# ScalarE rounds the first chunk of h before the third tile's weights, and VectorE takes these weights' low part one chunk earlier

## The diff under test

ScalarE rounds the first chunk of h at each of the six norms before it rounds the third split tile's weights, and the other seven chunks after them. VectorE's low part of block 0 of these weights stands behind the third scaled chunk and no longer behind the fourth; this holds at the four norms ahead of an MLP (the attention mixers have a function of their own, `queries`, which keeps it behind the fourth).

```diff
-        def norm_round(act, n):
+        def norm_round(act, n, key):
 
             for c in range(DC):
                 wait_h(act, n, c)
                 act.activation(x_high[:, c, :], hT[:, c, :], ACT.Copy).then_inc(sem("h_rounded"), 1)
+                if c == 0:
+                    ahead(round_weights, act, key)
...
         def second_pair(dve, L):
 
             def then(c):
-                if c == 3:
+                if c == 2:
                     ahead(rest_of_weights, dve, (L, "up", 0), 0)
             return then
...
                 if splits_h(n):
-                    ahead(round_weights, act, (L, "i", 0))
-                    norm_round(act, n)
+                    norm_round(act, n, (L, "i", 0))
                 [dsa_act, rwkv_act, s5_act][L % 3](act, L)
                 norm_root(act, norm_index(L, 1))
-                ahead(round_weights, act, (L, "up", 0))
-                norm_round(act, norm_index(L, 1))
+                norm_round(act, norm_index(L, 1), (L, "up", 0))
                 mlp_act(act, L)
```

## The computation

```python
def rms_norm(x, g):
    y = x32 * lax.rsqrt(jnp.mean(x32 * x32, axis=-1, keepdims=True) + EPS)
    return (y * g.astype(jnp.float32)).astype(x.dtype)

for i in range(DEPTH):
    h = rms_norm(x, norm_mix[i])
    x = x + mixer(h)                      # dsa_mixer, rwkv7_mixer or s5_mixer
    h = rms_norm(x, norm_ffn[i])
    x = x + conv_ffn(h, ffn_w_up[i], ffn_conv_w[i], ffn_conv_b[i], ffn_w_down[i])

def conv_ffn(h, w_up, conv_w, conv_b, w_down):
    u = h @ w_up                          # 1024 -> 5632
    ...
    return (jax.nn.silu(gate) * val) @ w_down
```

## Baseline

| | us |
|---|---|
| median of 3 runs | 1556.94 |
| lowest, highest | 1554.65, 1564.16 |
| the profiled execution's own time | 1560.63 |
| its span | 1558.9 |
| TensorE matmul busy | 1436.8 (92%) |
| VectorE busy | 1099.2 (71%) |
| ScalarE busy | 772.5 (50%) |
| GpSimd busy | 585.2 (38%) |

### One profiled run, no edit

One profiled execution on the slowest core, in us unless ns is written; L12 is line 12 of the kernel. 1 busy time (PEld: TensorE's weight loads), 2 busy tenths in 40 slices (PEclk: granted clock), 3 DMA queues, 4 the chain that ended last, 5 costly groups with the idle time before them and its releaser, 6 DMA issues.

```text
span 1558.9 us, 32946 instructions
## 1 busy us (share of the span) xinstructions
PE 1436.8 (92%) x13742; PEld 1346.4 (86%) x13742; DVE 1099.2 (71%) x1635; ACT 772.5 (50%) x1229; POOL 585.2 (38%) x319
## 2 busy tenths in 40 slices
PE   6989999999999889999997547999999898999998
PEld 6988999988887778999987447999989798999988
DVE  6696787734585466887698995697854498588752
ACT  4457575642251335666632204566554357565642
POOL 5222365541005103485540002455554132255553
PEclk9999999999999999999999768999999899999999
DMA  5542455552443002475551002555555343445553
GB/s 161 163 136 93 143 179 181 182 196 82 135 136 108 4 4 83 150 231 180 165 187 36 1 1 91 181 162 189 182 178 168 116 131 107 135 163 189 179 179 101
DMA packets 212054, 210.10 MB, mean 135 GB/s; under 512 B 12098, under 2 KB 211058, under 8 KB 211922
## 3 DMA queue, kind: packets, MB, share of 16 engines
q1 hardware_dynamic: 210784, 206.65, 41.2%
q0 software_dynamic: 800, 1.46, 0.5%
q10 hardware_dynamic: 338, 0.10, 0.0%
HBM read 207.15 MB, written 1.05 MB: 134 GB/s over the span
## 4 chain that ended last, share of the span: by engine, by line
PE 73%; DVE 22%; ACT 3%; issue 2%; DMA 0%; ACTq 0%; DVEq 0%; SPq 0%
PE psum L405 16%; PE psum L407 15%; PE psum L406 15%; PE psum L758 6%; PE psum L551 5%; DVE work L2418 4%; PE psum L760 3%; DVE w_low L388 3%; DVE x_low L505 2%; DVE work L500 1%; DVE work L1252 1%; ACT w_high L380 1%; DVE work L1264 1%; PE psum L1620 1%; PE psum L1634 1%
## 5 line engine op out<-in xcount | busy, mean ns | idle before, releaser
L388 POOL TENSOR_TENSOR w_low<-ring,w_high 128x1024 fp32r<-128x1024 f32 (+1 forms) x185 | 454.3, 2456 | 836.0 <-ACT w_high L380 791.4
L405 PE MATMUL psum<-x_high,w_high 128*128 128x256 f32 x1856 | 532.9, 287 | 12.9 <-DVE w_low L388 9.5
L407 PE MATMUL psum<-x_high,w_low 128*128 128x256 f32 x1856 | 527.8, 284 | 0.0
L406 PE MATMUL psum<-x_low,w_high 128*128 128x256 f32 x1856 | 527.7, 284 | 0.0
L380 ACT ACTIVATE w_high<-ring 128x1024 fp32r<-128x1024 f32 (+1 forms) x368 | 376.8, 1037 | 224.1 <-PE psum L407 132.6
L388 DVE TENSOR_TENSOR w_low<-ring,w_high 128x1024 fp32r<-128x1024 f32 x183 | 302.3, 1652 | 154.3 <-ACT w_high L380 153.2
L405 PEld LDWEIGHTS psum<-x_high,w_high 128*128 128x128 f32 x1856 | 358.8, 193 | 18.6 <-issue 13.9
L406 PEld LDWEIGHTS psum<-x_low,w_high 128*128 128x128 f32 x1856 | 358.9, 193 | 1.0 <-issue 1.0
L407 PEld LDWEIGHTS psum<-x_high,w_low 128*128 128x128 f32 x1856 | 358.8, 193 | 0.0
L758 PE MATMUL psum<-inner,w_high 128*128 128x512 f32 x528 | 186.6, 398 | 1.6 <-DVE w_low L388 1.6
L869 DVE SCALAR_TENSOR_TENSOR work<-psum,par,work 128x255 f32<-128x255 f32 (+1 forms) x352 | 144.6, 472 | 46.7 <-ACT work L790 46.5
(11 more groups left out here) (322 smaller groups left out, 2141.3 us busy)
## 6 DMA issues: line engine op xcount, KB each, us to landing
ring<-in_ffn_w_up_dram SPq DMA_DIRECT2D x88, 1024.0 KB, 5.1
ring<-in_ffn_w_down_dram SPq DMA_DIRECT2D x32, 1024.0 KB, 5.0
ring<-in_dsa_w_in_dram SPq DMA_DIRECT2D x28, 1024.0 KB, 5.2
ring<-in_ffn_w_down_dram SPq DMA_DIRECT2D x16, 768.0 KB, 4.3
ring<-in_rwkv_w_rkv_dram SPq DMA_DIRECT2D x12, 1024.0 KB, 5.0
ring<-in_dsa_w_out_dram SPq DMA_DIRECT2D x8, 1024.0 KB, 5.0
ring<-in_s_w_glu_dram SPq DMA_DIRECT2D x8, 1024.0 KB, 5.6
ring<-in_rwkv_w_out_dram SPq DMA_DIRECT2D x4, 1024.0 KB, 5.0
```

The source lines that it names most:

```text
L388: eng.tensor_tensor(low, raw, high.bitcast(F32), ALU.subtract).then_inc(sem("w_split", b), 1)
L405: pe.matmul(out_, lhs[0], rhs[0], start=start, stop=False, skip_group_check=True)
L406: pe.matmul(out_, lhs[0], rhs[1], start=False, stop=False, skip_group_check=True)
L407: return pe.matmul(out_, lhs[1], rhs[0], start=False, stop=stop, skip_group_check=True)
```

## Measured

New time over old: 0.997, so close to no change.

| | before | after |
|---|---|---|
| median of 20 runs, us | 1560.21 | 1555.76 |
| lowest to highest, us | 1554.65 to 1564.16 | 1549.30 to 1558.47 |
| ratio | | 0.997, 95% interval 0.9959 to 0.9981 |
| profiled execution's time, us | 1560.63 | 1553.80 |
| its span, us | 1558.9 | 1552.1 |

The medians differ by 4.45 us. By the ratio's interval the gain lies between 3.0 and 6.4 us.

The account below looks back on a forecast made before the run. TensorE was taken to bound the kernel, waiting on VectorE; 4.7 to 5.0 us from four MLP norms plus 0.1 to 0.2 at each attention norm gave 1556.9 - 5.1 = 1551.8 us, range 1548.0 to 1556.0.

Parts of the forecast that it names:

- The way to the other side: At all six norms: VectorE and GpSimd collide twice, GpSimd's low part ends last, TensorE starts 0.5 us later; 1560 us.

## Review

### Why the prediction was right

The prediction said 1551.8 us, 5.1 us less than before, with a range of 1548.0 to 1556.0. Measured were 1555.76 us, 4.45 us less than the 1560.21 before, and a ratio of 0.997 (0.9959 to 0.9981). The main cause of the gain: at each of the four MLP norms VectorE used to stand still for 1.74 us until the first chunk of h was rounded. It now works in that time, and so finishes the low parts (what rounding leaves over) of the third and of the fourth weight tile earlier. TensorE starts the fourth tile 1.22 to 1.23 us earlier (in layer 1, 14.70 us after the norm's root, ScalarE's square root, and 15.93 before). The four MLP stages, each from its norm's root to the next, got 4.89 us shorter together.

- The size: a gain of 5.1 us was forecast, and the medians differ by 4.45. The level was 4 us off, 3.3 of them because the forecast started from a median of 1556.94 us, of three runs, while twenty runs of the kernel before have 1560.21; so 1555.76 lies only 0.24 us inside the upper end of the range. The interval of the ratio leaves anything from 3.0 to 6.4 us.
- What bounds the kernel at the norm, TensorE waiting for VectorE's low part of the third tile's weights: right. The wait (printed as 1.16 or 1.17 us) is gone at all four MLPs.
- The order of events. Forecast for layer 0: the first low part of h done by 185.3, VectorE's low part of the weights from 185.8 to 187.05, GpSimd from 186.85 until 189.3 to 189.5, the second low part of h done near 189.7. The trace: 185.27, 185.79 to 187.02, 186.79 to 189.28, 189.56. These steps of VectorE and GpSimd held. TensorE's start of the third tile was mis-sized: 190.24 was forecast, the old start of 191.41 less the printed wait of 1.17, and it was 190.01. The norm's root comes 0.09 us earlier in this trace, and the printed wait leaves out 0.16 us (see the last section).
- GpSimd's subtraction as what stretches a low part of h from 0.4 to over 2.4 us: right, and shown. With that subtraction cut to 16 columns the operation took 0.42 us at the MLP norm, and 2.43 us at layer 3's attention norm, where the subtraction was whole, and the four MLP stages were 7.58 us shorter with the old order. In both orders VectorE comes free 0.28 us after GpSimd's subtraction ends (189.01 before, 189.56 after, in layer 0); with the change VectorE has by then also done the weights' low part and one more chunk. The Trainium skill has the rule on its page "SBUF — State Buffer", section "Who interferes with whom": a VectorE instruction with two inputs in SBUF contends with a GpSimd instruction that reads SBUF, and the one that comes second waits. The traces agree in both directions: 2.51 us for a low part that starts behind GpSimd's, and 2.49 instead of 2.40 us for GpSimd's when VectorE is 1 us into its own. The page also says that a VectorE instruction with at most one input in SBUF, outside the modes that use both ports, doesn't contend. The trace agrees: of the two tensors that VectorE's convolution steps read, one lies in PSUM, and they keep a spacing of 0.40 us (3.21 / 8) beside GpSimd's subtraction; all 352 of them in the kernel after took 0.465 to 0.485 us. The timeline after at layer 0's fourth tile, VectorE and GpSimd. GpSimd's 3.08 us are a wait in part: VectorE's low part ends at 196.13, and GpSimd 2.26 us after that, the same 2.26 us as at the third tile (187.02 to 189.28).

```profile
194.91 1.22 DVE L388 TENSOR_TENSOR w_low<-ring,w_high 128x1024 fp32r<-128x1024 f32 x1
...
195.31 3.08 POOL L388 TENSOR_TENSOR w_low<-ring,w_high 128x1024 fp32r<-128x1024 f32 x1 [6.04 <-ACT w_high L380]
...
196.18 3.21 DVE L871 SCALAR_TENSOR_TENSOR work<-psum,par,work 128x255 f32<-128x255 f32 x8
```

- That the third tile's wait of 1.17 us is gained, and nothing is given back at the fourth tile: right in the sum, wrong in both details, which nearly cancel. In layer 1, taking the third tile's wait away brings TensorE 1.40 us ahead (1.33 at the first matmul and 0.07 at the second, which had followed it by 0.19 instead of 0.12 us). VectorE's low part for the fourth tile comes 1.22 us earlier, so the wait there grows from 0.18 to 0.35 us and the stage keeps 1.23. So what a stage gains is set by how much earlier VectorE does the fourth tile's low part, a shift that the forecast had as about 1.2 us. That the printed wait of 1.17 us comes so near to it is luck.
- What the forecast left unsaid is that both edits are needed. With ScalarE's new order alone (the first chunk of h rounded before the weights), VectorE pauses 1.38 us for the second rounded chunk instead of 1.74 us for the first, still meets GpSimd, and the MLP stages together got only 0.74 us shorter, the whole kernel not measurably faster (ratio 1.0009, 1.0000 to 1.0018). With VectorE's new order alone (the weights' low part behind the third scaled chunk) the wait at the third tile fell to 0.43 us, that at the fourth rose to 0.92, and the kernel took the same time (ratio 1.0000, 0.9989 to 1.0010). Only together does VectorE do the weights' low part in the time in which it used to stand still, so that what GpSimd holds up afterwards is a part of h for which TensorE isn't waiting yet.
- The attention norms, a gain of 0.1 to 0.2 us each by an earlier start of the tile that is multiplied unsplit: right at layer 3, where it starts 0.18 us earlier (13.10 us after the root, before 13.28), and not borne out at layer 0 (13.49 us after, 13.38 before; the kernels of the experiments lie between 13.12 and 14.37, the old order at both ends). At layer 0 the low part of h doesn't meet GpSimd's subtraction even in the kernel before: that ends at 23.39, the first low part starts at 25.52 and takes 0.43 us, so there was nothing to gain by it. Layer 3's whole attention stage differs by 1.6 us between the two profiles, but it was as short with the old order kept at its norm (163.59 us, before 165.04): those 1.6 us are not the new order's.
- The way to the other side, GpSimd's low part ending last and TensorE starting later than before, didn't happen: in layer 0 it ended at 189.28, before TensorE went to the third tile at 190.01.

### What to carry to other kernels

When an engine works through one ordered chain and several of its results each hold TensorE, look for the time in which it stands still, and put into that pause the part that is wanted first; moving a part forward without filling a pause only passes the wait on to the next tile. Where two engines hold each other up, the order decides which operation pays: let it be one whose result isn't awaited yet. And judge a gain of 1 us per stage by the distance between two marks around that stage in the trace, since whole runs of one kernel differ by up to 10 us here.

### What the runs showed of the hardware that was not expected

A wait costs TensorE about 0.23 us more than the idle time printed beside it. In step, matmuls of 128x128 by 128x256 start every 0.12 us and take 0.28. The printed idle time counts from the end of the last matmul, but in step the next one would have started 0.16 us before that end (0.28 less 0.12); and after a wait the second matmul follows the first by 0.19 us instead of 0.12. Here that more than doubles the small one: the wait of 0.18 us before the fourth tile costs 0.41. Added up so for layer 1, the two waits (at the third and the fourth tile) are 1.40 + 0.41 = 1.81 us before, 0.66 + 1.15 = 1.81 with VectorE's new order alone, 1.22 + 0.41 = 1.63 with ScalarE's alone and 0.58 after, all of it at the fourth tile. The differences from before, 0, 0.18 and 1.23 us, are those of the stage lengths to within 0.05 us in the MLP stages of layers 0, 2 and 3. With no wait left 1.81 would be gained, and with GpSimd's subtraction cut to 16 columns these three stages were 1.73 to 1.79 us shorter. Layer 1's was 2.30 us shorter; what gave it the rest isn't shown.
